# Inner pre-norms of a two-layer hybrid: roots applied to the products in PSUM, x transposed unscaled

## What was changed

For the three inner hand-overs (n > 0), x is transposed without the pre-norm's root, straight from `xres` into banks 4 to 7. The root is multiplied in later: as the `scale` of SiLU and of GELU, in the product of gate and up, and in the difference of the two best logits. The squares for it are summed by ScalarE after its copies of the transposed x; GpSimd makes the roots, multiply-add and power, for pre-norm and post-norm alike. In the post-norm VectorE first multiplies by the weights and then applies the root together with the addition to x. TensorE transposes tile 0 after 14 warm-up products in place of 24, then makes 3 more, then waits for tile 1. ScalarE's loads for the block are issued after its copies.

```diff
+            def roots(ready, at_least, c, dst, out):
+                nonlocal n
+                for t in range(T):
+                    pool.wait_ge(ready, at_least + t + 1)
+                    g.tensor_scalar(st[:, dst + t:dst + t + 1], st[:, c + t:c + t + 1], 1.0 / D, EPS,
+                                    ALU.mult, ALU.add).then_inc(pool_chain, 1)
+                    n += 1
+                    pool.wait_ge(pool_chain, n)
+                    g.tensor_tensor(st[:, dst + t:dst + t + 1], st[:, dst + t:dst + t + 1], neg_half[:, 0:1],
+                                    ALU.pow).then_inc(out, 1)
...
-            powers(6)
-            powers(2)
-            powers(6)
-            powers(2)
+            roots(pss_done, 0, 4, 6, post_root)
+            roots(ss_done, 2, 0, 2, pre_root)
+            roots(pss_done, 2, 4, 6, post_root)
+            roots(ss_done, 4, 0, 2, pre_root)
...
 # ScalarE, pre_norm(n)
-                for t in range(T):
-                    if n == 0:
-                        act.wait_ge(x_in, 16)
-                    else:
-                        act.wait_ge(x_new, 2 * (n - 1) + t + 1)
-                    a.activation(xn[:, t, :], xres[:, t, :], ACT.Square,
-                                 accum_out=st[:, t:t + 1]).then_inc(ss_done, 1)
+                if n == 0:
+                    sums(lambda t: xn[:, t, :])
+                else:
+                    act.wait_ge(x_new, 2 * n)
...
-                for dst, src, s_ in loads:
-                    act.dma_start(dst, src).then_inc(s_, 16)
                 for c in range(KC):
...
-                    ins = a.activation(uT_h[:, c, :], ps[:, c // 2, (c % 2) * S:(c % 2) * S + S], ACT.Copy,
+                    ins = a.activation(uT_h[:, c, :], ps[:, xT_bank(n) + c // 2, (c % 2) * S:(c % 2) * S + S], ACT.Copy,
                                        scale=vec[:, g0 + c:g0 + c + 1])
...
+                for dst, src, s_ in loads:
+                    act.dma_start(dst, src).then_inc(s_, 16)
+                if n:
+                    sums(lambda t: gpost[:, :] if n == 3 else xn[:, t, :])
...
-                    a.activation(sg[:, t * 256:t * 256 + 256], ps[:, 4 + t, 0:256], ACT.Silu).then_inc(sg_done, 1)
+                    a.activation(sg[:, t * 256:t * 256 + 256], ps[:, 4 + t, 0:256], ACT.Silu,
+                                 scale=st[:, 2 + t:3 + t]).then_inc(sg_done, 1)
...
 # VectorE
+            def mix_norm(n):
+                dve.wait_ge(post_in, 16 * (n + 1))
+                for t in range(T):
+                    dve.wait_ge(pss_done, 2 * n + t + 1)
+                    link(v.tensor_tensor(xn[:, t, :].rearrange("p (h n) -> p h n", h=2), ps[:, 2 * t:2 * t + 2, :],
+                                         gpost[:, :].rearrange("p (h n) -> p h n", h=2), ALU.mult))
+                    dve.wait_ge(post_root, 2 * n + t + 1)
+                    v.scalar_tensor_tensor(out=xres[:, t, :], in0=xn[:, t, :], scalar=st[:, 6 + t:7 + t],
+                                           in1=xres[:, t, :], op0=ALU.mult, op1=ALU.add).then_inc(x_new, 1)
...
-                    v.tensor_tensor(hbuf[:, t * 256:t * 256 + 256], sg[:, t * 256:t * 256 + 256],
-                                    ps[:, 4 + t, 256:512], ALU.mult).then_inc(h_done, 1)
+                    v.scalar_tensor_tensor(out=hbuf[:, t * 256:t * 256 + 256], in0=ps[:, 4 + t, 256:512],
+                                           scalar=st[:, 2 + t:3 + t], in1=sg[:, t * 256:t * 256 + 256],
+                                           op0=ALU.mult, op1=ALU.mult).then_inc(h_done, 1)
...
+            dve.wait_ge(pre_root, 6)
             v.memset(acc[:, :, :], 0.0).then_inc(acc_done, 2)
...
-            v.tensor_tensor(st[:, 40:42], col[:, 2:4], col[:, 0:2], ALU.subtract).then_inc(ex_in, 1)
+            link(v.tensor_tensor(st[:, 40:42], col[:, 2:4], col[:, 0:2], ALU.subtract))
+            v.tensor_tensor(st[:, 40:42], st[:, 40:42], st[:, 2:4], ALU.mult).then_inc(ex_in, 1)
...
 # TensorE, pre_norm(n), and ahead of it
-                    pe.wait_ge(xn_done, 2 * n + t + 1)
+                    if n:
+                        if t:
+                            keep_warm(3, 7, P)
+                        pe.wait_ge(x_new, 2 * (n - 1) + t + 1)
+                    else:
+                        pe.wait_ge(xn_done, t + 1)
+                    x_ = xres if n else xn
                     for c in range(KC):
-                        last = t_.transpose(ps[:, c // 2, (c % 2) * S + t * P:(c % 2) * S + t * P + P],
-                                            xn[:, t, c * P:c * P + P], ident[:, :])
+                        last = t_.transpose(ps[:, xT_bank(n) + c // 2, (c % 2) * S + t * P:(c % 2) * S + t * P + P],
+                                            x_[:, t, c * P:c * P + P], ident[:, :])
...
-            keep_warm(24)
-            pe.wait_ge(x_new, 2)
+            keep_warm(14)
             pre_norm(1)
...
-            keep_warm(4)
+            keep_warm(4, 0)
```

More of the change, by code:

```diff
@@ L207, in x_tile, with xT_bank @@
             return ra[:, o:o + P]
+        def xT_bank(n):
+            return 4 if n else 0
         def tr_bank(i, nt):
@@ L238, in program @@
         ss_done, xn_done, xT_ps = sem("ss_done"), sem("xn_done"), sem("xT_ps")
+        post_root, pre_root = sem("post_root"), sem("pre_root")
         uh_done, ul_done, x_new = sem("uh_done"), sem("ul_done"), sem("x_new")
@@ L520, in _ @@
                             base=0, pattern=[[1, P]], channel_multiplier=-1).then_inc(route_consts, 1)
-            powers(6)
-            powers(2)
+            n += 1
+            roots(pss_done, 4, 4, 6, post_root)
+            roots(ss_done, 6, 0, 2, pre_root)
             pool.wait_ge(routed, 1)
@@ L568, in pre_norm, with sums @@
             def pre_norm(n, k=None, loads=()):
-                for t in range(T):
-                    if n == 0:
-                        act.wait_ge(x_in, 16)
-                    else:
-                        act.wait_ge(x_new, 2 * (n - 1) + t + 1)
-                    a.activation(xn[:, t, :], xres[:, t, :], ACT.Square,
-                                 accum_out=st[:, t:t + 1]).then_inc(ss_done, 1)
+                def sums(dst):
+                    for t in range(T):
+                        if n == 0:
+                            act.wait_ge(x_in, 16)
+                        else:
+                            act.wait_ge(ss_done, 2 * n + t)
+                        a.activation(dst(t), xres[:, t, :], ACT.Square,
+                                     accum_out=st[:, t:t + 1]).then_inc(ss_done, 1)
+                if n == 0:
+                    sums(lambda t: xn[:, t, :])
+                else:
+                    act.wait_ge(x_new, 2 * n)
                 g0 = (V_MIX, V_FFN)[n % 2] + KC * (n // 2)
@@ L723, in _ @@
             split_hi(20)
+            act.wait_ge(pre_root, 2)
             act.wait_ge(unit_used, 19)
@@ L754, in _ @@
             split_hi(52)
+            act.wait_ge(pre_root, 4)
             for cb in range(4):
@@ L768, in _ @@
                     a.activation(z[:, t, (cb % 2) * 512:(cb % 2) * 512 + 512], ps[:, 4 + 2 * (cb % 2) + t, :],
-                                 ACT.Gelu_apprx_tanh).then_inc(z_sb, 1)
+                                 ACT.Gelu_apprx_tanh, scale=st[:, 2 + t:3 + t]).then_inc(z_sb, 1)
                 if cb < 3:
@@ L1016, in pre_norm @@
             def pre_norm(n, k=None):
[L1017 to L1020, removed]
                 if n == 0:
+                    for t in range(T):
+                        dve.wait_ge(ss_done, t + 1)
+                        rsqrt(st[:, 2 + t:3 + t], st[:, t:t + 1], 1.0 / D)
+                        v.tensor_scalar(xn[:, t, :], xres[:, t, :], st[:, 2 + t:3 + t], None,
+                                        ALU.mult).then_inc(xn_done, 1)
                     dve.wait_ge(vec_ps, 1)
@@ L1031, in pre_norm @@
                         dve.wait_ge(uh_done, 4 * n + c // 2 + 1)
-                    ins = v.scalar_tensor_tensor(out=uT_l[:, c, :], in0=ps[:, c // 2, (c % 2) * S:(c % 2) * S + S],
+                    ins = v.scalar_tensor_tensor(out=uT_l[:, c, :], in0=ps[:, xT_bank(n) + c // 2, (c % 2) * S:(c % 2) * S + S],
                                                  scalar=vec[:, g0 + c:g0 + c + 1], in1=uT_h[:, c, :].bitcast(F32),
@@ L1043, in post_norm @@
                     rsqrt(st[:, 6 + t:7 + t], st[:, 4 + t:5 + t], 1.0 / D)
[L1044 to L1049, removed]
+                    src, dst, g = acc[:, t, :], xn[:, t, :], gfin
                     link(v.scalar_tensor_tensor(out=dst, in0=src, scalar=st[:, 6 + t:7 + t],
@@ L1239, in _ @@
             split_lo(17)
-            post_norm(0)
+            mix_norm(0)
             pre_norm(1)
@@ L1265, in _ @@
             split_lo(20)
+            dve.wait_ge(pre_root, 2)
             ffn_h(0)
@@ L1274, in _ @@
             split_lo(51)
-            post_norm(1)
+            mix_norm(1)
             pre_norm(2)
@@ L1321, in _ @@
             split_lo(61)
```

(16 more changed lines are left out.)

## The computation

```python
def rms_norm(x, g):
    xf = x.astype(jnp.float32)
    y = xf * lax.rsqrt(jnp.mean(xf * xf, axis=-1, keepdims=True) + EPS)
    return (y * g.astype(jnp.float32)).astype(x.dtype)

    h = x
    for layer in range(DEPTH):
        u = rms_norm(h, norm_mix_pre[layer])
        m = mixer_nsa_conv(u, ...) if layer % 2 == 0 else mixer_gmlp(u, ...)
        h = h + rms_norm(m, norm_mix_post[layer])
        u = rms_norm(h, norm_ffn_pre[layer])
        f = swiglu(u, ...) if layer % 2 == 0 else moe_swiglu(u, ...)
        h = h + rms_norm(f, norm_ffn_post[layer])

def swiglu(x, w_gate, w_up, w_down):
    return (jax.nn.silu(x @ w_gate) * (x @ w_up)) @ w_down

def mixer_gmlp(u, w_in, ...):
    z = jax.nn.gelu(u @ w_in)
    ...

def moe_swiglu(x, w_router, ...):
    logits = (h @ w_router).astype(jnp.float32)
    top_logit, top_e = lax.top_k(logits, TOP_K)
    top_w = jax.nn.softmax(top_logit, axis=-1)
    ...
```

## Where the time went without the edit

| | |
|---|---|
| time, median of 3 runs | 1548.95 us (1543.82 to 1552.66) |
| the profiled execution's own time | 1549.73 us |
| its span in the trace | 1547.9 us |
| mean granted TensorE clock | 0.966 |
| busy: PE, PEld, VectorE, ScalarE, GpSimd | 90%, 63%, 69%, 56%, 15% |
| chain that ended last: PE, VectorE, ScalarE, issue, DMA | 66%, 17%, 9%, 4%, 2% |
| 180 to 500 us, the three hand-overs in it: DMA | 12% to 75% busy by stage |
| 500 to 1548 us, the experts: DMA | 89% busy, 326 GB/s |
| there, PE's wait for VectorE's low parts | 73.4 us in 66 waits |
| there, the DMA queue's longest wait totals, for products to free buffers | 170.6 us and 165.5 us |

### Its profile

How to read it: one execution, slowest core, us unless ns; L and a number is a source line. 1 busy time by engine, 2 the same in 40 slices (tenths; PEclk the granted TensorE clock), 3 DMA queues, 4 the chain that set the end, 5 groups by cost and what they waited for, 6 DMA issues and landing times.

```text
span 1547.9 us, 21755 instructions
## 1 busy us (share of the span) xinstructions
PE 1385.7 (90%) x6805; PEld 981.2 (63%) x6806; DVE 1066.2 (69%) x1003; ACT 863.0 (56%) x885; POOL 231.9 (15%) x176
## 2 busy tenths in 40 slices
PE   8987899999898688879998888889999999888886
PEld 8975778888777444546665444446788788445442
DVE  4898454545574667367775777776888888876775
ACT  5354343444532566356665666575777677666663
POOL 0790000000000210020000500501500600600000
PEclk9986799999999799989999999999999999999999
DMA  9731135555408399847776999999999899999993
GB/s 321 248 113 51 55 128 186 190 190 190 137 23 304 110 375 396 319 143 256 257 260 212 332 397 392 396 396 391 395 380 338 317 371 347 335 392 395 393 394 137
DMA packets 200607, 424.18 MB, mean 274 GB/s; under 512 B 9887, under 2 KB 46963, under 8 KB 200563
## 3 DMA queue, kind: packets, MB, share of 16 engines
q1 hardware_dynamic: 195732, 419.57, 74.7%
q10 hardware_dynamic: 4830, 4.00, 0.9%
HBM read 422.49 MB, written 1.05 MB: 274 GB/s over the span
## 4 chain that ended last, share of the span: by engine, by line
PE 66%; DVE 17%; ACT 9%; issue 4%; DMA 2%; ACTq 1%; DVEq 1%; POOL 0%; SPq 0%; POOLq 0%
PE ps L1579 15%; PE ps L1581 14%; PE ps L1580 14%; DVE w_lo L1007 6%; PE ps L2026 6%; ACT w_hi L555 5%; PE ps L2027 5%; DVE raw L1077 2%; PE ps L1984 2%; DMA raw<-in_moe_w_up 2%; PE ps L2095 2%; PE ps L2146 2%; PE ps L2132 2%; DVE w_lo L1001 1%; ACT raw L853 1%
## 5 line engine op out<-in xcount | busy, mean ns | idle before, releaser
L1007 DVE TENSOR_TENSOR w_lo<-raw,w_hi 128x2048 fp32r<-128x2048 f32 x266 | 599.9, 2286 | 149.9 <-ACT w_hi L555 149.7
L555 ACT ACTIVATE w_hi<-raw 128x2048 fp32r x266 | 505.3, 1914 | 110.7 <-PE ps L1581 33.5
L1579 PE MATMUL ps<-w_hi,ra 128*128 128x512 f32 (+2 forms) x704 | 276.3, 392 | 14.2 <-DVE w_lo L1007 8.1
L2026 PE MATMUL ps<-w_hi,ra 128*128 128x512 f32 x490 | 209.5, 427 | 84.2 <-DVE w_lo L1007 73.4
L1581 PE MATMUL ps<-w_hi,ra 128*128 128x512 f32 (+2 forms) x704 | 268.8, 382 | 0.0
L1580 PE MATMUL ps<-w_lo,ra 128*128 128x512 f32 (+2 forms) x704 | 268.6, 382 | 0.0
L2026 PEld LDWEIGHTS ps<-w_hi,ra 128*128 128x128 f32 x490 | 94.1, 192 | 179.9 <-DVE w_lo L1007 134.7
L1001 DVE TENSOR_TENSOR w_lo<-raw,w_hi 128x2048 fp32r<-128x2048 f32 x62 | 142.8, 2306 | 91.9 <-ACT w_hi L550 91.6
L2027 PE MATMUL ps<-w_lo,ra 128*64 128x512 f32 x490 | 196.0, 400 | 0.0
L1579 PEld LDWEIGHTS ps<-w_hi,ra 128*128 128x128 f32 (+1 forms) x704 | 130.7, 186 | 63.6 <-issue 19.4
L550 ACT ACTIVATE w_hi<-raw 128x2048 fp32r<-128x2048 f32 x62 | 118.6, 1916 | 67.0 <-PE ps L1581 65.4
(11 more groups left out here) (276 smaller groups left out, 1679.7 us busy)
## 6 DMA issues: line engine op xcount, KB each, us to landing
raw<-in_moe_w_up SPq DMA_DIRECT2D x112, 1024.0 KB, 9.2
raw<-in_moe_w_gate SPq DMA_DIRECT2D x112, 1024.0 KB, 9.0
raw<-in_moe_w_down SPq DMA_DIRECT2D x112, 1024.0 KB, 10.3
raw<-in_ffn_w_gate SPq DMA_DIRECT2D x22, 512.0 KB, 3.7
raw<-in_ffn_w_up SPq DMA_DIRECT2D x22, 512.0 KB, 4.7
raw<-in_ffn_w_down SPq DMA_DIRECT2D x11, 1024.0 KB, 4.8
raw<-in_nsa_conv_w_in SPq DMA_DIRECT2D x9, 1024.0 KB, 12.0
raw<-in_gmlp_w_in SPq DMA_DIRECT2D x8, 1024.0 KB, 5.0
```

Source lines behind the costliest of these rows:

```text
L555: a.activation(w_hi[:, p % PARTS, :], moe_raw(e, p, b), ACT.Copy).then_inc(hi_done, n)
L1007: v.tensor_tensor(w_lo[:, p % PARTS, :], moe_raw(e, p, b), w_hi[:, p % PARTS, :].bitcast(F32), ALU.subtract).then_inc(lo_done, n)
L1579: t_.matmul(dst, lh, rh, start=start, stop=False)
L2026: t_.matmul(dst, both, rh, start=start, stop=False)
```

## Timing with the edit

The kernel needs nearly the same time, 0.28% less.

The changed kernel takes 1541.87 us (median of 21 executions, 1537.93 to 1546.17), the kernel before, measured beside it, 1546.1 us (1542.89 to 1554.42). The ratio is 0.9972, with a 95% interval of 0.9962 to 0.9982: 4.3 us, 2.8 to 5.9, less. The profiled execution took 1540.31 us.

The account below looks back on a forecast made before the run. The prediction took the kernel to be bound by a serial chain between engines at three hand-overs, after first mixer, dense block and second mixer. The terms 2.8 + 3.1 + 2.8 - 0.3 = 8.4 us gave 1540.5 us, range 1535 to 1547.

Parts of the forecast that it names:

- The chain of the hand-overs: At the three hand-overs, second square sum, root and scaling leave the path, TensorE comes last: 2.8, 3.1, 2.8 us won.
- The moved sums fall under products already provided for: After the hand-overs, moved sums, roots and loads hide under following products, two units being already split; no cost was given.
- Routing: After the router, GpSimd's late root delays VectorE's accumulator clearing by a few tenths, plus one small operation: 0.3 us lost.
- The rival with a lower clock: Changed warm-up lowers the clock after three hand-overs, with slow GpSimd multiply-add (1.9 us) and late roots: about 1557 us; slower 0.05.
- The gain lasts to the end, since the weight stream waits for freed buffers: In the experts, the weight stream ahead waits for freed buffers, so the whole 8.4 us was expected to last.

## Looking back

### Why the prediction was right in its direction, and where it failed

The kernel got faster, by 4.3 us in place of the 8.4 that were forecast. That is 0.28%, and the forecast had held a gain of over 0.5% for the likelier (0.53 against 0.42 for less). That 1541.87 us lies so near the 1540.5 us named is in part luck: the 8.4 us were taken from 1548.95 us, a median of three executions, and the same kernel measured beside the changed one took 1546.1. From there the forecast gain would have led to 1537.7 us. Ahead of the experts the change won about what was said: the three hand-overs are 9.8 us shorter, and the dense block gives 1.8 of that back. The experts then gave back about half, through a new stop of 6.02 us in which TensorE stands at the start of the fourth expert.

**The chain of the hand-overs: right.** The step was that the second square sum, its root and the scaling pass leave the path, that the first root runs beside VectorE's pass, and that TensorE then comes last. It was sized 2.8, 3.1 and 2.8 us and measured 3.06, 3.68 and 3.05. TensorE did come last: tile 1's transposes started 0.78 us after x was new. With TensorE made to wait for the second root again, each hand-over grew by 1.49 us, which is 40% to half of what each won. GpSimd's multiply-add, estimated at 0.3 us, took 0.19.

**The moved sums fall under products already provided for: wrong.** The step said that two units of weights are already split into high and low parts when the dense block starts. One was. The split of the next stood behind the copies and the moved square sums, and TensorE waited 1.19 us for its low part; the dense block grew by 1.81 us. With the sums put ahead of the copies, where ScalarE is idle anyway, the block took 188.78 us in place of 190.22, and the hand-overs stayed as short. The sum had no term for this.

**Routing: about the size said, but not by that way.** The forecast was a few tenths, as GpSimd's late root holds up VectorE's clearing of the accumulator. It held it up by more, 2.61 us, and this cost nothing, as VectorE then waited less for the logits, 0.91 us in place of 3.17. The routing took 15.61 us in place of 15.45; the added small operation, 0.16 us long, would be enough for the difference. Across all the runs it took 13.9 to 15.9 us, so tenths can't be told apart.

**The rival with a lower clock did not come.** Around the first two hand-overs (190 to 214 and 384 to 416 us) the granted clock is 1.00 in both kernels, and in the routing behind the third its mean is 0.88 before and 0.87 after.

**The gain lasts to the end, since the weight stream waits for freed buffers: wrong, and the main miss.** With the experts left out of both kernels, the changed one is 9.1 us faster (513.84 us against 522.97); 7.5 us of this lie in the hand-overs, the dense block and the routing. With the experts it wins 4.3. So the experts lose 3 to 5 us, and the main cause is a new stop of TensorE at the fourth, with packets of instructions arriving. There it stood 6.02 us while two 16 KB packets of instructions came in, and then ran at a granted clock of 0.50 for 6 us; this expert took 115.72 us in place of 109.04, while the weight stream stayed near full (383 GB/s in place of 394). The change removes 21 warm-up products and so moves all of TensorE's code behind them. That this is enough was shown on the kernel before: with 21 warm-up products fewer and nothing else changed, the fourth expert got a stop of 6.09 us and took 115.63 us, and the kernel went to 1552.04 us from 1546.51 (ratio 1.0027, 1.0008 to 1.0047). In the changed kernel, products that are never executed, put ahead of the experts' code, moved the stop to the third expert (9.43 and 9.56 us) or the fifth (6.08 us). That the stop hangs on the place of the code is shown by this; that TensorE waits there for the load of its own instructions is read from the packets. None of the places tried got rid of the stop in the profiled executions, so what the gain would be without it is not measured as a median; the part ahead of the experts puts it at 7.5 to 9.1 us.

The bracket of the long idle named a low part of VectorE's that was not what TensorE lacked: the one it needed of the weights had been ready for 0.6 us when the idle began, and that of x was whole 5.1 us before it ended. What gave the stop away was the same stretch in both kernels, side by side, and the DMA queue that carries instructions.

### What to carry to other kernels

Taking a root off the path between two products, because a number per row commutes with the product, is worth what leaves the chain of a hand-over with it. Here the whole rearrangement won 3 to 3.7 us each, 1.49 of it by the second square sum and root; but look where the work that has left the path stands in its engine's queue, and put it into that engine's idle time ahead of the next need, not behind it. A change that adds or removes instructions moves all code behind it. In a kernel that branches among long pieces of code, compare such a change with one that only moves the code, before the difference is put down to the work.

### What the runs showed of the hardware

A stop of TensorE that came with packets of instructions at the entry of an expert took 6.0 to 6.2 us where it newly fell on the fourth or the fifth, where the weight stream moved some 390 to 400 GB/s, and 9.4 to 9.6 us on the third, with 118 to 132 GB/s there. Busy times hardly show it: TensorE's rose from 93.57 to 95.52 us at the fourth. It showed as idle time put down to "issue" or to whichever semaphore came last, and as packets on a queue of their own. At the fourth and the fifth the granted clock fell to 0.50 by the end of the stop and stayed there for some 6 us. Twenty-one products less, the last of them some 460 us earlier, were enough to bring the stop about.
